# Wide products with a sum and a GpSimd scaling in the input projection of an even decoder layer, in a two-layer hybrid trunk

**Trace summary.** How to read it: one execution, slowest core, us unless ns; L and a number is a source line. 1 busy time by engine, 2 the same in 40 slices (tenths; PEclk the granted TensorE clock), 3 DMA queues, 4 the chain that set the end, 5 groups by cost and what they waited for, 6 DMA issues and landing times.

```text
span 2680.8 us, 48042 instructions
## 1 busy us (share of the span) xinstructions
PE 2592.3 (97%) x17454; PEld 2297.3 (86%) x17454; DVE 1904.6 (71%) x2981; ACT 1268.0 (47%) x1721; POOL 389.3 (15%) x376
## 2 busy tenths in 40 slices
PE   7999999989999999999999999998999999999998
PEld 7888888878888888888888888887888888888886
DVE  5666666667666566656789999997676656665666
ACT  5444444445554344334466555554555434433444
POOL 0011111102110011001112122111111001100112
PEclk9999999999999999999999999999999999999999
DMA  6222222234555555555454444443455555555553
GB/s 247 96 97 100 106 100 96 87 106 172 191 188 188 186 188 188 190 187 188 170 204 164 152 170 153 160 156 141 162 199 188 188 188 188 188 188 188 188 167 131
DMA packets 65716, 437.93 MB, mean 163 GB/s; under 512 B 9424, under 2 KB 10832, under 8 KB 16848
## 3 DMA queue, kind: packets, MB, share of 16 engines
q1 hardware_dynamic: 61776, 435.84, 46.3%
q10 hardware_dynamic: 3840, 0.70, 0.1%
HBM read 434.41 MB, written 2.10 MB: 163 GB/s over the span
## 4 chain that ended last, share of the span: by engine, by line
PE 89%; DVE 7%; ACT 2%; issue 1%; DMA 0%; POOL 0%; SPq 0%; DVEq 0%; ACTq 0%; POOLq 0%
PE acc L317 49%; PE acc L352 27%; PE acc L314 5%; DVE w_low L307 2%; PE mixer_banks L1549 2%; PE mixer_banks L1264 1%; ACT w_high L302 1%; PE mixer_banks L1353 1%; PE mixer_banks L1366 1%; ACT arena L635 0%; PE mixer_banks L1368 0%; DVE arena L955 0%; DVE arena L967 0%; DMA w_raw<-w_even 0%; DVE arena L964 0%
## 5 line engine op out<-in xcount | busy, mean ns | idle before, releaser
L307 DVE TENSOR_TENSOR w_low<-w_raw,w_high 128x1024 fp32r<-128x1024 f32 x838 | 1055.8, 1261 | 430.3 <-ACT w_high L302 420.4
L302 ACT ACTIVATE w_high<-w_raw 128x1024 fp32r<-128x1024 f32 x838 | 883.6, 1059 | 951.8 <-PE acc L352 932.6
L317 PE MATMUL acc<-h_split,w_high 128*128 128x512 f32 x3840 | 978.5, 394 | 6.3 <-DVE arena L374 6.3
L317 PEld LDWEIGHTS acc<-h_split,w_high 128*128 128x128 f32 x3840 | 689.9, 189 | 128.1 <-issue 5.4
L352 PEld LDWEIGHTS acc<-h_split,w_low 128*128 128x128 f32 x4576 | 631.2, 191 | 39.7
L352 PE MATMUL acc<-h_split,w_low 128*128 128x256 f32 x4576 | 661.3, 283 | 0.0
L317 PE MATMUL acc<-mix_split,w_high 128*128 128x512 f32 x1908 | 491.9, 395 | 4.5 <-DVE arena L372 2.1
L317 PEld LDWEIGHTS acc<-mix_split,w_high 128*128 128x128 f32 x1908 | 342.5, 189 | 67.1 <-issue 5.3
L476 POOL TENSOR_TENSOR arena<-arena,norm_scale 128x256 f32<-128x256 f32 x152 | 165.2, 1087 | 1446.3 <-DVE arena L374 1445.1
L352 PEld LDWEIGHTS acc<-mix_split,w_low 128*128 128x128 f32 x1876 | 260.2, 190 | 21.2
L314 PE MATMUL acc<-h_split,w_high 128*128 128x256 f32 x1600 | 247.0, 297 | 28.1 <-DVE arena L372 14.2
(11 more groups left out here) (252 smaller groups left out, 1675.6 us busy)
## 6 DMA issues: line engine op xcount, KB each, us to landing
w_raw<-w_gu SPq DMA_DIRECT2D x176, 1024.0 KB, 4.8
w_raw<-w_down SPq DMA_DIRECT2D x64, 1024.0 KB, 5.0
w_raw<-w_odd SPq DMA_DIRECT2D x64, 1024.0 KB, 4.8
w_raw<-w_even SPq DMA_DIRECT2D x50, 1024.0 KB, 4.9
w_raw<-w_down SPq DMA_DIRECT2D x32, 768.0 KB, 4.2
w_raw<-w_odd_out SPq DMA_DIRECT2D x16, 1024.0 KB, 4.8
w_raw<-w_even_out SPq DMA_DIRECT2D x10, 1024.0 KB, 4.8
w_raw<-w_even_out SPq DMA_DIRECT2D x6, 896.0 KB, 4.5
```

The source lines that it names most:

```text
L302: act.activation(wh[:, self.res, ks], raw[:, self.raw, ks], ACT.Copy).then_inc(high_done, 1)
L307: dve.tensor_tensor(wl[:, self.res, ks], raw[:, self.raw, ks], wh[:, self.res, ks].bitcast(F32), ALU.subtract).then_inc(low_done, 1)
L317: pe.matmul(acc[self.acc][:, 0:2 * T], wh[:, self.res, k], flat(both), start=k == 0, stop=stop)
```

**Timings so far.**

| what | value |
|---|---|
| median time | 2682.55 us |
| profiled execution: own time, span | 2682.55 us, 2680.8 us |
| PE, DVE, ACT, POOL busy share of the span | 97%, 71%, 47%, 15% |
| granted TensorE clock, mean | 0.992 |
| chain that ended last, by engine | PE 89%, DVE 7%, ACT 2% |
| layer 0's projection: blocks x k tiles in the narrow form (L314, x1600) | 50 x 16 |
| eviction with the norm scale on DVE (L372), x50 | 0.42 us |
| eviction by a sum on DVE (L374), x240 | 0.69 us |
| scaling on POOL (L476), x152 | 1.09 us |
| half block of high parts on ACT (L302), of low parts on DVE (L307) | 1.06 us, 1.26 us |
| PE waited at L314 for DVE L372, 70 to 566 us | 14.2 us, 7 times |
| PE waited at L1353, L1264 (wq) and L1336 for DVE, same stretch | 12.5, 5.8 and 3.8 us |
| DVE waited for PE at L1031 and L1028, 165 to 525 us | 29.2 us and 16.9 us, 6 times each |
| step 1, ACT: second sigmoid (L592) starts, lasts | 137.66 us, 0.47 us |
| step 1, PE: first `dense(16)` starts | 135.92 us |

**Task.**

```python
D_MODEL, SEQ, RW_WIDTH, DA_WIDTH, FFN_HIDDEN = 2048, 256, 1024, 1024, 5632

def rms_norm(x, g, eps=1e-6):
    return x * rsqrt(mean(x * x, axis=-1) + eps) * g

# layer 0
h = rms_norm(x, attn_norm_g[0])
p = h @ even_w_in[0]                                  # (256, 2048) @ (2048, 6304)
qa, ka, va = split(p[..., :3 * DA_WIDTH], 3)
a_out = diff_attention(qa, ka, va, ...)               # 8 heads
b_out = rwkv7_time_mix(p[..., 3 * DA_WIDTH:], ...)    # 16 heads of 64
x = x + concatenate([a_out, b_out]) @ even_w_out[0]
# layer 1
p = rms_norm(x, attn_norm_g[1]) @ odd_w_in[0]
x = x + hgrn2(p, ...) @ odd_w_out[0]
# after either mixer, and at the end
x = x + (silu(h @ w_gate) * (h @ w_up)) @ w_down      # h = rms_norm(x, ffn_norm_g)
out = rms_norm(x, final_norm_g)

def rwkv7_time_mix(p, mu, w0, w_up, a0, a_up, g_up, k_k, k_a, r_k, ...):
    prev = pad(p)[:, :-1]
    xm = p + (prev - p) * mu
    r, k, v, wl, al, gl = split(xm)
    w_log = -softplus(-(w0 + tanh(wl) @ w_up)) - 0.5
    a = sigmoid(a0 + al @ a_up)
    kk = k * k_k / norm(k * k_k)                      # per head
    k = k * (1 + (a - 1) * k_a)
    ...                                               # state update over time, chunked in the kernel
```

**Change tried.** The `narrow` form goes away. Before, each k tile of layer 0's projection had two 256-column products with the high weights, both added into one 256-column region, and DVE evicted it by one multiplication with the norm scale. After, it has one 512-column product into two regions, DVE adds the two (`reduce_sum`), and POOL multiplies the result in place by the norm scale, counted by a new semaphore `even_scaled`, which the readers of q, k, v, r and so on wait for. Besides, ACT does `high(3)` and the table load ahead of the Square that feeds `rw_sq`; PE asks for `rw_sq` after 8 k tiles of `dense` and not after 16, and gives the 8 to the next stretch; DVE and ACT run steps 1 to 6 in a loop of three rounds of two steps; a wait for `rw_end` in PE's step 7 goes.

```diff
--- before.py
+++ after.py
@@ -258,7 +258,7 @@
         for group in (
             "consts_in gains_in x_in0 x_in1 x_in2 x_in3 credits sq sq_sum sq_total norm_ln norm_rstd h32 h_high h_low out_done",
             "lam_dve lam_act",
-            "dve_once low_mixed low_acts",
+            "dve_once low_mixed low_acts even_scaled",
             "gate_scaled hid_silu hid_scaled hid_prod hid_high hid_done hg_scaled",
             "rw_par rw_late rw_xr rw_xk rw_xv rw_za rw_sig rw_a rw_b rw_mid rw_e1 rw_e2 rw_ebm rw_scl rw_sq rw_kk",
             "rw_ss rw_ssmax rw_ssln rw_rn rw_prep rw_t1 rw_at rw_bt rw_kt rw_rt rw_rk rw_bonus rw_bv rw_vt rw_vn",
@@ -283,8 +283,8 @@
 
 
 
-            def __init__(self, base, i=None, step=0, kt=KT, narrow=False):
-                self.kt, self.narrow = kt, narrow
+            def __init__(self, base, i=None, step=0, kt=KT):
+                self.kt = kt
                 self.n = base if i is None else base + step * i
                 self.loads = base // RAW + 1 if i is None else base // RAW + 1 + step // RAW * i
                 self.raw, self.res, self.acc = base % RAW, base % RES, base % 2
@@ -307,15 +307,6 @@
                 dve.tensor_tensor(wl[:, self.res, ks], raw[:, self.raw, ks],
                                   wh[:, self.res, ks].bitcast(F32), ALU.subtract).then_inc(low_done, 1)
 
-            def high_products(self, pe, k, both, stop):
-
-                if self.narrow:
-                    for c in range(2):
-                        pe.matmul(acc[self.acc][:, 0:T], wh[:, self.res, k], both[:, c], start=k == 0 and c == 0, stop=False,
-                                  skip_group_check=True)
-                else:
-                    pe.matmul(acc[self.acc][:, 0:2 * T], wh[:, self.res, k], flat(both), start=k == 0, stop=stop)
-
             def tile(self, pe, k, split, incs=(1, 1)):
 
                 if k % HALF == 0:
@@ -325,7 +316,7 @@
 
                     pe.wait_ge(evac_done, self.n + 1)
                 stop = k == self.kt - 1
-                self.high_products(pe, k, split[:, k], stop)
+                pe.matmul(acc[self.acc][:, 0:2 * T], wh[:, self.res, k], flat(split[:, k]), start=k == 0, stop=stop)
                 last = pe.matmul(acc[self.acc][:, 0:T], wl[:, self.res, k], split[:, k, 0], start=False, stop=stop,
                                  skip_group_check=True)
                 if k % HALF == HALF - 1 or k == self.kt - 1:
@@ -344,7 +335,7 @@
                     pe.wait_ge(evac_done, self.n + 1)
                 src = lambda k: at[k] if at else k
                 for k in ks:
-                    self.high_products(pe, k, split[:, src(k)], k == self.kt - 1)
+                    pe.matmul(acc[self.acc][:, 0:2 * T], wh[:, self.res, k], flat(split[:, src(k)]), start=k == 0, stop=k == self.kt - 1)
                 if begins:
 
                     pe.wait_ge(low_done, 2 * self.n + half + 1 + 2 * RAW)
@@ -368,9 +359,6 @@
             def evacuate(self, dve, dst):
 
                 self.result(dve)
-                if self.narrow:
-                    dve.tensor_tensor(dst, acc[self.acc][:, 0:T], nrs, ALU.mult).then_inc(evac_done, 1)
-                    return
                 dve.reduce_sum(dst, acc[self.acc].rearrange("p (s t) -> p t s", s=2), AX.X).then_inc(evac_done, 1)
 
             def wait_evacuated(self, eng):
@@ -402,7 +390,7 @@
 
         def even_block(j, i=None):
 
-            return lambda u: Block(EVEN + 6 * j + 6 + u, i, 12, narrow=True)
+            return lambda u: Block(EVEN + 6 * j + 6 + u, i, 12)
 
         def evacuated(eng, n):
 
@@ -485,20 +473,30 @@
                         pool.tensor_tensor(nss, nss, nsq[:, u], ALU.add).then_inc(S["sq_sum"], 1)
 
             def even_step(j, more=True):
-                pool.wait_ge(evac_done, 6 * j + 9)
+                def scale_next(u):
+                    if more or u < 0:
+                        scale(EVEN + 6 * j + 6 + u, even_dst[u], "even_scaled")
+
+                scale_next(-1)
+                pool.wait_ge(S["even_scaled"], 6 * j + 7)
                 pool.wait_ge(S["at_end"], j + 1)
                 for c in range(2):
                     pool.tensor_tensor(qk[:, c], aqk[:, c], cst[:, C_COS:C_COS + T], ALU.mult).then_inc(S["at_cos"], 1)
+                scale_next(0)
                 pool.wait_ge(S["rw_L"], 2 * j + 2)
                 for l in range(1, LEVELS - 1):
 
                     pool.wait_ge(S["rw_Z"], 6 * j + max(l - 2, 0))
                     pool.tensor_tensor(Xb[:, l % 2], Ld, bc(half_mask(l), 4), ALU.mult).then_inc(S["rw_X"], 1)
+                    if l in (2, 4):
+                        scale_next(l // 2)
 
                 pool.wait_ge(S["rw_TT"], 7 * j + 6)
                 pool.tensor_tensor(Tf.rearrange("p n (a b) -> p n a b", a=2), TT[:, :, 1].unsqueeze(2).broadcast_to([P, 4, 2, 64]),
                                    head_ones.rearrange("p (a b) -> p a b", a=2).unsqueeze(1).broadcast_to([P, 4, 2, 64]),
                                    ALU.mult).then_inc(S["rw_Tf"], 1)
+                scale_next(3)
+                scale_next(4)
 
             def ffn(layer):
                 pool.wait_ge(S["norm_rstd"], 2 + 2 * layer)
@@ -514,6 +512,10 @@
                 add_squares(2 + 2 * layer, KT // 4)
 
             pool.wait_ge(S["norm_rstd"], 1)
+            scale(LOWRANK, r3[:, 0, 1:], "even_scaled")
+            scale(LOWRANK + 1, r3[:, 1, 1:], "even_scaled")
+            for u in range(5):
+                scale(EVEN + u, even_dst[u], "even_scaled")
             pool.wait_ge(S["consts_in"], 16)
             even_step(0)
             with pool.Fori(0, 3) as i:
@@ -590,10 +592,11 @@
                 act.wait_ge(S["rw_za"], j + 1)
                 act.activation(lw, bank(5)[:, 0:T], ACT.Sigmoid, bias=pj[:, P_W0:P_W0 + 1]).then_inc(S["rw_sig"], 1)
                 act.activation(ag, bank(0)[:, 0:T], ACT.Sigmoid, bias=pj[:, P_A0:P_A0 + 1]).then_inc(S["rw_a"], 1)
+                act.preload_act_table_set("natural_log_exp_and_others")
+
+                high(3)
                 act.wait_ge(S["rw_xv"], j + 1)
                 act.activation(d3[:, 2], xm[:, 1], ACT.Square, scale=pj[:, P_KK:P_KK + 1]).then_inc(S["rw_sq"], 1)
-                act.preload_act_table_set("natural_log_exp_and_others")
-                high(3)
 
                 act.wait_ge(S["rw_b"], 2 * j + 2)
                 act.wait_ge(S["rw_mid"], 2 * j + 2)
@@ -687,8 +690,11 @@
                 for half in range(2):
                     Block(EVEN + u + 2).high(act, half)
             act.preload_act_table_set("sigmoid_and_others")
-            for j in range(NRW):
-                even_step(j, even_block(j), more=j < NRW - 1)
+            even_step(0, even_block(0))
+            with act.Fori(0, 3) as i:
+                for e in range(2):
+                    even_step(1 + 2 * i + e, even_block(1 + e, i))
+            even_step(7, even_block(7), more=False)
 
             def square(base, norm=None, gain=None):
 
@@ -850,10 +856,9 @@
             dve.memset(b_sum[:, :, 0:1], 0.0).then_inc(S["dve_once"], 1)
             for n in range(2):
                 Block(LOWRANK + n + 2).low(dve, 0)
-                dve.wait_ge(S["norm_rstd"], 1)
                 dve.wait_ge(S["dve_once"], 2)
-                Block(LOWRANK + n, narrow=True).evacuate(dve, r3[:, n, 1:])
-                dve.wait_ge(evac_done, n + 3)
+                Block(LOWRANK + n).evacuate(dve, r3[:, n, 1:])
+                dve.wait_ge(S["even_scaled"], n + 1)
                 dve.tensor_tensor(d3[:, n], r3[:, n, 0:T], r3[:, n, 1:], ALU.subtract).then_inc(S["dve_once"], 1)
                 dve.wait_ge(S["dve_once"], n + 3)
                 dve.scalar_tensor_tensor(xm[:, n], d3[:, n], gn[:, G_MUW + n:G_MUW + n + 1], r3[:, n, 1:],
@@ -884,7 +889,7 @@
                     block(u).evacuate(dve, even_dst[u])
 
 
-                dve.wait_ge(evac_done, 6 * j + 7)
+                dve.wait_ge(S["even_scaled"], 6 * j + 5)
                 dve.wait_ge(S["rw_end"], j + 1)
                 dve.wait_ge(S["rw_par"], 32 * j + 32)
                 dve.tensor_scalar(omka, pj[:, P_KA:P_KA + 1], -1.0, 1.0, ALU.mult, ALU.add).then_inc(S["rw_prep"], 1)
@@ -1055,10 +1060,13 @@
             dve.wait_ge(S["consts_in"], 16)
             for u in range(5):
                 Block(EVEN + u + 2).low(dve, 0)
-                Block(EVEN + u, narrow=True).evacuate(dve, even_dst[u])
+                Block(EVEN + u).evacuate(dve, even_dst[u])
                 Block(EVEN + u + 2).low(dve, 1)
-            for j in range(NRW):
-                even_step(j, even_block(j), more=j < NRW - 1)
+            even_step(0, even_block(0))
+            with dve.Fori(0, 3) as i:
+                for e in range(2):
+                    even_step(1 + 2 * i + e, even_block(1 + e, i))
+            even_step(7, even_block(7), more=False)
 
             added = [KT]
 
@@ -1253,12 +1261,12 @@
                 if m < 4:
                     for k in range(KT):
```

(18 more changed lines are left out.)

**Effect.** New time over old: 1.0076, so slower.

The changed kernel takes 2702.82 us (median of 4 runs, 2700.93 to 2703.85) against 2682.55 us: slower by 0.76% (ratio 1.0076, 95% interval 1.0059 to 1.0092), 20.3 us. The direction was as forecast; the time lies 1.8 us above the range, and the loss is 2.7 times the 7.5 us of the forecast. The profiled execution took 2699.04 us with a span of 2697.3 us, so the traces hold 16.5 us of the 20.3: the profiled execution was the fastest one of this kernel, and where the other 3.8 us lie isn't shown.

What follows compares the result with a forecast made beforehand. TensorE was taken to bound the even steps, except in first halves, where it waits for VectorE. Pace -5, exchanged wait -1, loop with evictions +11, POOL's scaling +2 gave +7 us: 2690 us, range 2678 to 2701.

Steps and rivals of the forecast that it cites:

- term for waits in a loop: VectorE's chain, looped steps: some 14 dependent pairs start after 0.15 us, written out 0.03 us: +1.6 us a step.
- What bounds the even steps: Even steps: TensorE bounds them, except each first half, where it waits for an almost never idle VectorE.
- The pace of the wide form, -5 us: Layer 0's projection: 0.01 us less a k tile, 0.5 us per second half, 1.2 us ahead of step 0.
- The loop, +11 us with the evictions: Six looped steps: evictions +0.8, dependent pairs +1.6, earlier Square gives back 0.6; +1.8 us each, about +11 us.
- Three evictions, 0.27 us more each: VectorE's chain ahead of PE's last wait: three evictions each take 0.27 us more, +0.8 us a step.
- POOL beside VectorE: No term for slowed VectorE; only PE's rotation product perhaps waiting 0.3 us more for POOL's scaling, +2 us.
- The exchanged wait, -0.2 us a step: PE's 2.03 us eviction wait becomes a new 1.8 us wait for ACT's Square: net -0.2 us a step.
- a way to 2668 us: Rival: loop's 0.12 us hidden or one pair's, Square in time, 14.2 us eviction waits largely gone; faster given 0.15.

**Why the prediction had the direction right and the size wrong.**

The kernel lost 20.3 us. The main cause is the loop on VectorE: with the steps written out on VectorE and ScalarE the changed kernel took 2689.3 us, 13.5 us less, and with them written out on VectorE alone 2690.7 us, 12.2 us less. In the profile VectorE stands still for 4.5 us at each of the two points where its loop jumps back, 9 of these us. The second cause is that POOL now works beside VectorE in its densest stretch: with POOL's cosine products moved out of it the kernel took 2695.2 us, 7.7 us less. With both it took 2682.4 us against 2682.3 us before. The direction was partly luck: without its term for waits in a loop, which the traces don't bear out, the forecast's own sum would have been -3 us. The medians make a chain:

| kernel | us | step from the one above |
|---|---|---|
| before | 2682.3 to 2682.7 | |
| wide product, sum, POOL's scaling (steps written out, cosine products first, old order of the Square) | 2689.8 | +7.1 |
| and the new order of the Square and of `dense` | 2682.4 | -7.4 |
| and the loops on VectorE and ScalarE | 2695.2 | +12.8 |
| and POOL's scaling ahead of the cosine products (the whole change) | 2702.8 | +7.7 |

**What bounds the even steps: right.** It was forecast that PE waits for VectorE in the first half of a step and for nobody in the second. In step 1 the part from the first product to the attention scores (L1336 before, L1342 after) grew by 1.95 us; from there to the transposes of the attention weights PE took 12.5 us in both kernels, and the rest of the step fell from 32.5 to 32.1 us.

**The pace of the wide form, -5 us: right, by one profile of each kernel.** The second half of a step gained 0.36 us, and step 0 began 1.6 us earlier: 8 x 0.36 + 1.6 = 4.5 us. (The start of step 0 alone is loose: the seven profiles of kernels with the wide form have it between 66.9 and 68.2 us.) The time doesn't show the gain, since the sum and POOL's scaling, put in with the wide product, cost more. With these three alone the kernel took 2689.8 us, 7.1 us more than before: in step 1 PE did 0.6 us less work and waited 1.7 us more, 0.47 of it for the scaling, 0.27 at the eviction and 0.86 ahead of the attention scores.

**The loop, +11 us with the evictions: the sum near by luck, the mechanism wrong. This is the step that failed.** Some 10 of the 11 us were the loop's; written out again, the steps gave back 13.5 us. The forecast took a gap of 0.15 us between two instructions of layer 1's loop, against 0.03 us in written out code, as the price of a wait in a loop, and multiplied it by 14 pairs in six steps. In the changed kernel such pairs in the loop stand 0.03 us apart (145.94 + 0.43 to 146.40 us). The 0.15 us belongs to instructions that write to a slice picked by the loop's index, `mh[:, h]`: L1054 and L1056 show 0.16 and 0.14 us in all six passes of the loop and 0.03 to 0.04 us in the two that are written out, and L1025 and L1027, the other two of the kind in a step, show 0.14 us. The real price is the jump back: VectorE issued nothing for 4.52 and 4.50 us, and PE stood for over 5 us each time. The steps at a round's head took 71.6 us against 67.1 us. The Trainium skill, "Runtime: NRT & Kernel Launch", section "Instruction fetch mechanics", says that a taken branch to a target outside the fetched window forces a DMA fetch before execution goes on; the trace agrees so far as each of the two stops has one packet on an instruction queue. That the stop is such a fetch is argued; that it comes from the loop is shown by the run without it. Layer 1's loop, whose body is one step of 26.5 us, shows 0.17 us there (L1234 to L1173), and ScalarE's loop over the same two even steps 1.6 us. The trace has 79 instructions in the first of these bodies, 195 in the second, and 280 in that of VectorE's loop over two even steps; no run varied the length.

**Three evictions, 0.27 us more each: right in the length** (0.69 against 0.42 us); two of the three stood in the chain that set PE's wait, 0.54 us.

**POOL beside VectorE: missed, put at nothing.** The forecast gave POOL's scaling a price as latency alone, 0.3 us a step at the rotation product; it was 0.46 us. But the scaling of block -1, and behind it in POOL's program the two cosine products, now run while VectorE does three multiplications with both inputs in SBUF, and each of these took 0.96 us in place of 0.42 us: 1.6 us a step in the chain that PE waits for. With one POOL instruction there, one of the three was slow; with one-column scalings (the scaling of all other columns left out) none was, and the kernel took 5.9 us less than with full ones, by estimate some 3 of them as PE's wait for the scaling (0.46 us, seven times) went too. The Trainium skill, "SBUF — State Buffer", section "SBUF: two separate sides", says that VectorE and GpSimd share a port pair as an exclusive lock, held for a whole instruction, when VectorE has two SBUF inputs and GpSimd reads SBUF, or when VectorE is in a mode that uses both ports; the trace agrees, one slow VectorE instruction for each POOL instruction in this stretch, by 0.54 us, and POOL's one-column instruction, 0.19 us by itself, took 1.10 us beside a VectorE instruction of 1.22 us and ended 0.05 us behind it.

**The exchanged wait, -0.2 us a step: right in kind, too small.** The wait for the eviction (2.03 us) did turn into one for the Square (1.37 us in step 1 of the changed kernel, 1.8 forecast). But putting the old order back, in the kernel without loops and with the cosine products first, cost 7.4 us and not 1. By the profiles 2.7 us are in steps 1 to 6, 0.45 us each, as the single wait was 2.3 us against 1.17 + 0.45 us; 2.7 us are in step 0, which had no such wait with the new order; 1.8 us are behind the even steps, where both kernels have the same instructions: behind the same wait of 2.98 us PE's clock was 0.50 in one of them, and 16 products took 3.68 and not 2.18 us. After some of the 2.3 us waits the clock was 0.50 too (eight k tiles in 3.66 and not 2.08 us), but these steps were no longer than the others.

**The range.** Its upper end, 2701 us, had no term for a stop of VectorE at the jump nor for POOL beside it. The forecast also named a way to 2668 us: the 0.12 us belong to that one pair of instructions, and the Square comes in time. The first came true in the main, as the gap belongs to computed addresses; the second did not (1.37 us in step 1), and the way too had neither the jump nor POOL in it.

**What to carry to other kernels.**

A loop on the engine that the others wait for can be paid at each jump back: look at the head of a round for idle time that ends with "issue". A slow clock behind such a stop costs only what the next wait doesn't take up. Before work goes to GpSimd, lay its instructions over VectorE's in time, and those behind them in its program too: each that ran beside VectorE's chain of multiplications in SBUF cost that chain 0.54 us here, wherever its result was needed. And before a gap in one row becomes the price of many, compare two instructions that differ in one thing only.

**What the runs showed of the hardware.**

- The jump back of a body of two even steps held VectorE for 4.52 and 4.50 us; that of a body of one step of layer 1 showed 0.17 us. ScalarE, in a loop over the same two even steps, stopped for 1.59 and 1.57 us at the jumps and for 1.14 to 1.25 us at the other steps.
- An idle PE of 2.3 us was followed by a granted clock of 0.50 in four of seven steps of one run (3.66 and not 2.08 us for the same eight products), one of over 5 us by 0.50 in all six cases of three runs. Of steps 1 to 6 of that run, those at half clock were no longer than the others, as PE's next wait for VectorE took it up.
- An instruction that writes to an address from the loop's index started 0.14 to 0.16 us after its input's end, one with a fixed address 0.03 us, both in a loop.
- POOL's multiplication of 256 columns took 1.55 to 1.65 us where it started beside a weight split of VectorE, and 0.64 to 0.73 us elsewhere; that of one column took 1.10 and 0.19 us. A full one beside VectorE's chain slowed one of its two-input multiplications from 0.42 to 0.96 us, or one with a single input from 0.29 to 0.83 us; the one-column one slowed none of the chain. A VectorE instruction with one of its two inputs in PSUM (L960) was no slower beside POOL, 0.68 us.
